# Folded norms and transposes on VectorE in a delta rule, activation tables by hand, and Newton steps on ScalarE

### What is the reference?

```python
def rmsnorm(x, w):
    y = xf * lax.rsqrt(jnp.mean(xf * xf, axis=-1, keepdims=True) + NORM_EPS)
...
def l2norm(t):
    return t * lax.rsqrt(jnp.sum(t * t, axis=-1, keepdims=True) + 1e-6)
...
    q = l2norm(q) * GDN_HEAD_K ** -0.5          # per head, 128 wide
    k = l2norm(k)
    kk = jnp.einsum('nbhtk,nbhsk->nbhts', kc, kc)
    a_mat = jnp.where(strict, bc[..., :, None] * kk * dec, 0.0)
    rhs = jnp.concatenate([kc * (bc * jnp.exp(gc))[..., None], vc * bc[..., None]], axis=-1)
    sol = lax.linalg.triangular_solve(a_mat, rhs, left_side=True, lower=True, unit_diagonal=True)
    ...
    qk = jnp.einsum('nbhtk,nbhsk->nbhts', qc, kc) * dec
    def step(state, inp):
        v_new = u_n - w_n @ state
        o = qg_n @ state + qk_n @ v_new
        state = gend_n * state + kdec_n^T @ v_new
...
    y = oh * lax.rsqrt(jnp.mean(oh * oh, axis=-1) + NORM_EPS) * w    # norm of each head's output
```

### What was edited?

The norm of k is folded into the solve: K is used as it stands; the squared length per token is summed from K's transposed copy (with no product of ones), and enters as a factor per token of A^T and of the new values, with its root in the right side. The norm of q is folded into the norm of the head's output: the squares of q, scaled by the norm's small constant, are added to those of the output before the sum by TensorE. Only A^T is built, not A. X's transpose is made by VectorE's transpose of 32x32 blocks in the levels in which X has blocks of at most 32; for the last level TensorE still makes it. ScalarE's tables are loaded by hand, one with logarithm and exponential, one with hyperbolic tangent and exponential. In the combine the Newton step moves from VectorE to ScalarE. Cut to its core:

```diff
-COL_EPS, COL_EPS4, COL_LNHQ, COL_LNGQ = range(4)
+COL_EPS, COL_EPS4, COL_LNHQ, COL_GO, COL_HALF, COL_1P5 = range(6)
...
+LN_EXP, TANH_EXP = "natural_log_exp_and_others", "exp_and_others"
...
# GpSimd
-                    t.wait("dx", g + 1)
-                    o = c4(gs(DEC, g))
-                    t.done(nc.gpsimd.affine_select(out=o, in_=o, compare_op=ALU.is_gt, ...), "dec")
...
# ScalarE, trunk
+            A, use = nc.scalar.activation, nc.scalar.preload_act_table_set
...
-                            for i in range(NG if l and g == 0 else 0):
-                                t.wait("pXT", 2 * (l - 1) + i + 1)
-                                t.done(A(gs(Y_, i), bank_at[("XT", l - 1, i)][:], ACT.Copy), "XT")
+                            for i in range(NG if l == 5 and g == 0 else 0):
+                                t.wait("pXT", i + 1)
+                                t.done(A(gs(Y_, i), bank_at[("XT", i)][:], ACT.Copy), "XT")
                     split(1)
+                    use(TANH_EXP)
                     project_out("F", "thF", H["kh"], ACT.Tanh, scale=0.5)
...
+                    use(LN_EXP)
                     t.done(A(H["lf"][:], H["kh"][:], ACT.Ln, ...), "lf")
+                    use(TANH_EXP)
...
-                        t.done(A(gs(tmp["q"], g), gs(conv["q"], g), ACT.Square), "sqc")
+                        t.done(A(gs(QSQ, g), gs(conv["q"], g), ACT.Square, scale=P * EPS ** 0.5), "sqc")
...
-                        t.done(A(gs(DEC, g), gs(DM, g), ACT.Exp, scale=-1.0), "dx")
-                        t.done(A(gs(tmp["k"], g), gs(conv["k"], g), ACT.Square), "sqc")
+                        t.done(A(gs(DECT, g), gs(DM, g), ACT.Exp), "dx")
+                    use(LN_EXP)
                     for g in range(NG):
                         t.done(A(gs(H["kh"], g), bank_at[("NH", g)][:], ACT.Ln, ...), "lnh")
-                    norms = [("k", 0), ("k", 1), ("q", 0), ("q", 1)]
-                    for m, (n_, g) in enumerate(norms):
-                        t.done(A(gs(tmp[n_], g), bank_at[("N", m)][:], ACT.Ln, bias=col(COL_EPS4)), "lnc")
-                    for m, (n_, g) in enumerate(norms):
-                        t.done(A(gs(tmp[n_], g), gs(tmp[n_], g), ACT.Exp, scale=-0.5, ...), "rc")
+                    for g in range(NG):
+                        t.wait("pKT", g + 1)
+                        t.done(A(gs(KSQ, g), bank_at[("KT", g)][:], ACT.Square), "ksq")
+                    t.wait("kss", 2)
+                    t.done(A(KN[:, K_HR], KN[:, K_SS], ACT.Ln, bias=col(COL_EPS4)), "kln")
+                    t.done(A(KN[:, K_HR], KN[:, K_HR], ACT.Exp, scale=0.5, bias=col(COL_HALF)), "khr")
...
+                    use(TANH_EXP)
-                    for g in range(NG):
-                        copies(g, "at", gs(AT_, g), bank_at[("AT", g)][:], need="pAT")
...
-                        t.done(A(VN[:, c % 2, :], bank_at[("VN", c)][:, 0:P], ACT.Copy), "vn")
+                        t.done(A(VN[:, c % 2, :], bank_at[("VN", c)][:, 0:P], ACT.Copy, scale=KN[:, K_W, c:c + 1]), "vn")
...
# VectorE, trunk
                                 t.done(merge(V, X_, g, l + 1, False, ...), "X")
+                                if l < 4:
+                                    t.wait("X", 2 * l + g + 1)
+                                    t.done(V.transpose(gs(Y_, g), gs(X_, g)), "yt")
...
-                    for m in range(4):
-                        t.wait("rc", m + 1)
-                        b, g = conv["kq"[m // 2]], m % 2
-                        t.done(V.tensor_tensor(gs(b, g), gs(b, g), gs(tmp["kq"[m // 2]], g), ALU.mult), "nrm")
+                    for g in range(NG):
+                        t.done(V.tensor_copy(c4(gs(Y_, g)), over_chunks(ident)), "eye")
+                    for g in range(NG):
+                        t.wait("ksq", g + 1)
+                        t.done(V.tensor_reduce(KN[:, K_SS, g * CPG:(g + 1) * CPG], c4(gs(KSQ, g)), AX.X, ALU.add), "kss")
+                    t.done(V.tensor_scalar(KN[:, K_SE], KN[:, K_SS], 4 * EPS, None, ALU.add), "kw")
+                    t.done(V.reciprocal(KN[:, K_R2], KN[:, K_SE]), "kw")
+                    t.done(V.tensor_tensor(KN[:, K_W], KN[:, K_R2], GC[:, KB], ALU.mult), "kw")
+                    t.done(V.tensor_scalar(KN[:, K_NW], KN[:, K_W], -1.0, None, ALU.mult), "kw")
+                    (RK and KDEC of both groups, moved up from behind the first merge)
                     for g in range(NG):
                         t.wait("pKK", g + 1)
                         t.wait("dec", g + 1)
                         for c in range(CPG * g, CPG * (g + 1)):
-                            last = V.scalar_tensor_tensor(ck(A_, c), ck(bank_at[("KK", g)], c % CPG), GC[:, KB, c:c + 1],
-                                                          ck(DEC, c), ALU.mult, ALU.mult)
-                        t.done(last, "A")
+                            last = V.scalar_tensor_tensor(ck(AT_, c), ck(bank_at[("KK", g)], c % CPG), KN[:, K_NW, c:c + 1],
+                                                          ck(DECT, c), ALU.mult, ALU.mult)
+                        t.done(last, "at")
-                        merge(V, X_, g, 0, False, half_data(gs(A_, g), 1, False))
                         t.done(merge(V, Y_, g, 0, True, half_data(gs(AT_, g), 1, True)), "xy")
+                        t.wait("xy", g + 1)
+                        t.done(V.transpose(gs(X_, g), gs(Y_, g)), "yt")
...
+                            t.done(V.tensor_tensor(gs(QSQ, 0), gs(QSQ, 0), gs(OSQ, 0), ALU.add), "osum")
...
# TensorE, trunk
-                            if l == 0 and g == 1:
-                                turned("KT", "kdec", conv["k"], groups=[1])
-                            for i in range(NG if l and g == 0 else 0):
+                            for i in range(NG if l == 5 and g == 0 else 0):
                                 t.wait("X", 2 * (l - 1) + i + 1)
                                 ... (TensorE's transposes of X)
-                            if l:
-                                t.wait("XT", 2 * (l - 1) + g + 1)
+                            if l == 5:
+                                t.wait("XT", g + 1)
+                            else:
+                                t.wait("yt", 2 * l + g + 1)
...
-                    for m, (n_, g) in enumerate((("k", 0), ("k", 1), ("q", 0), ("q", 1))):
-                        t.wait("sqc", (3 if n_ == "k" else 1) + g)
-                        t.done(mm(out[:], ones, gs(tmp[n_], g), start=True, stop=True), "pN")
+                    t.wait("c2", 2)
+                    turned("KT", "kdec", conv["k"])
                     project(6, "Gv", 1, "rawv")
-                    t.wait("nrm", 2)
-                    products("KK", "A", conv["k"], conv["k"])
-                    t.wait("nrm", 4)
+                    products("KK", "at", conv["k"], conv["k"])
                     products("QK", "qkd", conv["k"], conv["q"])
-                    turned("AT", "at", A_, need="A")
-                    turned("KT", "kdec", conv["k"], groups=[0])
...
# router and experts, ScalarE: one table each, loaded at the start
+            nc.scalar.preload_act_table_set(LN_EXP)
+            nc.scalar.preload_act_table_set(TANH_EXP)
...
# combine, VectorE
-                V.tensor_scalar(y(3), y(0), 1.0 / D, EPS, ALU.mult, ALU.add)
-                V.tensor_tensor(y(4), y(2), y(2), ALU.mult).then_inc(E["nt"], 1)
-                V.tensor_tensor(y(5), y(4), y(3), ALU.mult).then_inc(E["nt"], 1)
-                V.tensor_scalar(y(6), y(5), -0.5, 1.5, ALU.mult, ALU.add).then_inc(E["nt"], 1)
-                V.tensor_tensor(y(7), y(6), y(2), ALU.mult).then_inc(E["nt"], 1)
# combine, ScalarE
+            nc.scalar.preload_act_table_set(LN_EXP)
                 A(junk[:], ht[i][:], ACT.Square, accum_out=y(0)).then_inc(E["sq"], 1)
+                A(y(3), y(0), ACT.Identity, scale=1.0 / D, bias=...).then_inc(E["ln"], 1)
                 A(y(1), y(0), ACT.Ln, scale=1.0 / D, bias=...).then_inc(E["ln"], 1)
                 A(y(2), y(1), ACT.Exp, scale=-0.5).then_inc(E["r0"], 1)
+                A(y(4), y(2), ACT.Square).then_inc(E["nt"], 1)
+                A(y(5), y(4), ACT.Copy, scale=y(3)).then_inc(E["nt"], 1)
+                A(y(6), y(5), ACT.Identity, scale=-0.5, bias=...).then_inc(E["nt"], 1)
+                A(y(7), y(6), ACT.Copy, scale=y(2)).then_inc(E["nt"], 1)
```

More of the change, by code:

```diff
@@ L86, in constant_tables @@
     c[:, C_COL + COL_LNHQ] = math.log(0.5 * P ** -0.5)
-    c[:, C_COL + COL_LNGQ] = math.log(P ** -0.5)
+    c[:, C_COL + COL_1P5] = 1.5
+    c[:, C_COL + COL_GO] = 4 * P * EPS * EPS
+    c[:, C_COL + COL_HALF] = math.log(0.5)
     c[:, C_TOK:C_TOK + NT] = i[:, None] + P * np.arange(NT)[None, :]
@@ L103, in psum_banks @@
     level = lambda l: [(("A", l, g), None) for g in range(NG)]
-    solve = lambda l: [(("P", l, 0), None)] + [(("XT", l - 1, g), None) for g in range(NG if l else 0)] + \
+    solve = lambda l: [(("P", l, 0), None)] + [(("XT", g), None) for g in range(NG if l == 5 else 0)] + \
```

(102 more changed lines are left out.)

50 lines of the change are left out of this document (16 added, 34 removed).

### What does the profiler show before the change?

How to read it: one execution, slowest core, us unless ns; L and a number is a source line. 1 busy time by engine, 2 the same in 40 slices (tenths; PEclk the granted TensorE clock), 3 DMA queues, 4 the chain that set the end, 5 groups by cost and what they waited for, 6 DMA issues and landing times. The chain is left out here.

```text
span 2495.1 us, 38417 instructions
## 1 busy us (share of the span) xinstructions
PE 2222.5 (89%) x11930; PEld 1812.5 (73%) x11930; DVE 1489.8 (60%) x2567; ACT 1268.8 (51%) x1954; POOL 393.0 (16%) x380
## 2 busy tenths in 40 slices
PE   5999999999979999999999599983999999999940
PEld 3887887888857888878888578873777776666720
DVE  5554645536555536555455356666777776666748
ACT  5464444543654543645436344441666655555648
POOL 0211102002102002120020000001334322222300
PEclk9999999999989999999999899986999999999975
DMA  2101101011021011011010243424999999999968
GB/s 106 43 18 44 35 25 43 26 35 42 10 94 35 26 35 40 20 43 34 18 51 18 101 164 135 148 104 165 369 364 362 354 366 356 355 360 351 342 237 334
DMA packets 96412, 362.33 MB, mean 145 GB/s; under 512 B 18480, under 2 KB 34992, under 8 KB 71728
## 3 DMA queue, kind: packets, MB, share of 16 engines
q1 hardware_dynamic: 68656, 293.58, 32.5%
q0 software_dynamic: 20736, 41.99, 4.3%
q10 hardware_dynamic: 6912, 25.17, 2.5%
HBM read 327.11 MB, written 67.11 MB: 158 GB/s over the span
## 5 line engine op out<-in xcount | busy, mean ns | idle before, releaser
L896 PE MATMUL ps<-hT_hi,W_hi 128*128 128x512 f32 x1024 | 420.2, 410 | 15.4 <-issue 15.4
L898 PE MATMUL ps<-hT_hi,W_lo 128*128 128x512 f32 x1024 | 403.7, 394 | 2.2 <-issue 2.2
L897 PE MATMUL ps<-hT_lo,W_hi 128*128 128x512 f32 x1024 | 402.6, 393 | 0.0
L1739 DVE TENSOR_TENSOR e_w_lo<-e_wgu,e_w_hi 128x1024 fp32r<-128x1024 f32 x192 | 229.4, 1222 | 144.8 <-ACT e_w_hi L1685 138.7
L1685 ACT ACTIVATE e_w_hi<-e_wgu 128x1024 fp32r<-128x1024 f32 x192 | 196.7, 1055 | 194.4 <-DMA e_wgu<-in_w_up 133.2
L896 PEld LDWEIGHTS ps<-hT_hi,W_hi 128*128 128x128 f32 x1024 | 195.2, 191 | 56.3 <-issue 22.2
L1802 PE MATMUL e_gu<-e_w_hi,e_x_hi 128*128 128x512 f32 x512 | 227.3, 444 | 8.6 <-DVE e_x_lo L1746 8.6
L898 PEld LDWEIGHTS ps<-hT_hi,W_lo 128*128 128x128 f32 x1024 | 194.3, 190 | 46.1 <-issue 4.9
L897 PEld LDWEIGHTS ps<-hT_lo,W_hi 128*128 128x128 f32 x1024 | 195.1, 190 | 36.0 <-issue 1.9
L1804 PE MATMUL e_gu<-e_w_hi,e_x_lo 128*128 128x512 f32 x512 | 202.0, 395 | 0.0
L1803 PE MATMUL e_gu<-e_w_lo,e_x_hi 128*128 128x512 f32 x512 | 200.9, 392 | 0.0
(11 more groups left out here) (366 smaller groups left out, 4549.1 us busy)
## 6 DMA issues: line engine op xcount, KB each, us to landing
e_wgu<-in_w_gate SPq DMA_DIRECT2D x48, 1024.0 KB, 9.2
e_wgu<-in_w_up SPq DMA_DIRECT2D x48, 1024.0 KB, 21.2
e_wd<-in_w_down SPq DMA_DIRECT2D x48, 1024.0 KB, 15.9
W<-in_w_proj SPq DMA_DIRECT2D x65, 512.0 KB, 3.6
k_wgu<-in_w_gate SPq DMA_DIRECT2D x16, 1024.0 KB, 8.9
k_wgu<-in_w_up SPq DMA_DIRECT2D x16, 1024.0 KB, 20.8
k_wd<-in_w_down SPq DMA_DIRECT2D x16, 1024.0 KB, 15.6
c_y<-tmp_y SPq DMA_DIRECT2D x16, 1024.0 KB, 11.9
```

The lines of the kernel that those rows point to most:

```text
L896: mm(out, l_hi, r_hi, start=(k == 0), stop=False)
L897: mm(out, l_hi, r_lo, start=False, stop=False)
L898: return mm(out, l_lo, r_hi, start=False, stop=(k == KD - 1))
L1739: V.tensor_tensor(by_gate(part_of(w_lo, q)), raw_part(i, q), by_gate(part_of(w_hi, q)).bitcast(F32), ALU.subtract).then_inc(E["wlo"], 1)
```

### How fast was the old version?

| what | value |
|---|---|
| median of three runs | 2497.52 us |
| profiled execution, time and its span | 2496.72 us, 2495.1 us |
| busy: TensorE matmul, VectorE, ScalarE, GpSimd | 2222.5, 1489.8, 1268.8, 393.0 us |
| mean granted TensorE clock | 0.953 |
| table loads of ScalarE in one body of the trunk | 6 of 1.283 us |
| table loads at the router's lines L1276 and L1279 | 16 of 1.283 us at each |
| router: TensorE idle before L1494, released by VectorE's `r_xn` | 6.4 us in all |
| VectorE in a head: copy, product, merge of 512 columns; a tap of 1024 | 0.42, 0.68, 0.43; 1.28 us |
| combine: from one tile's first Newton step to the next tile's | 4.54 us |

### Faster or slower?

Run time went down by 2.8%.

The kernel after takes 2427.89 us (median of four runs, 2423.87 to 2432.09), the kernel before beside it 2497.32 us: a ratio of 0.9722, with a 95% interval of 0.9699 to 0.9745. That is 69 us less. The profiled execution of the kernel after took 2432.09 us with a span of 2430.4 us, 64.7 us under the span before, so it is one of the longer of the four.

The account below looks back on a forecast made before the run. The prediction took TensorE to bound the trunk, and VectorE and full DMA engines the combine. Savings of 54 us in the heads, 3 in the router and 7 in the combine sum to 64 us: 2434 us, between 2414 and 2458 us.

Parts of the forecast that it names:

- TensorE bounds the trunk, and what leaves it leaves the time: Trunk heads: 7.8 us of TensorE's instructions leave each head, 6.8 us net, as long as the other engines keep up.
- The rival: Trunk, activations put back: ScalarE's relief is what was won, about 5 us a head, up to 40 us; no chance given.
- A level of the solve (one doubling of the blocks of the triangle's inverse) costs 3.9 us, and a transpose on VectorE 0.6 us: Solve in each head: VectorE needs 3.4 us a level, TensorE 3.6, so levels of 3.9 us; transposes estimated at 0.6 us.
- 54 us for eight heads: Trunk: a net saving of 6.8 us a head, 54 us for eight heads.
- Tables are worth 3 us, in the router: Router: two table loads a tile go, but TensorE idles only 6.4 us for the normed rows, so 3 us.
- Table loads in a head stay at six: Trunk heads: ScalarE's table loads per head stay at six.
- 7 us in the combine, by the Newton step, held back by the loads: Combine: Newton steps take 0.83 of VectorE's 4.54 us a tile, 13 us for 16 tiles; full DMA engines leave 7 us.
- The sum, 2434 us: Whole kernel: 54 + 3 + 7 = 64 us less, 2434 us, between 2414 and 2458 us; faster 0.94.
- The forecast's strongest way to the other side: Solve: VectorE's transpose costs 2 us, a level 6.5 us instead of 4.5, time 2533 us; chance of slower 0.05.

### Why was the prediction right, and where its terms were not?

The main cause is that TensorE bounds the heads of the trunk, and the change takes instructions from it that other engines do in their idle time or that need not be done. The second cause, worth more than a quarter of the gain, is that ScalarE's table loads go from stretches in which TensorE has nothing to do. Three measurements add up to nearly the whole gain of 69.4 us: VectorE's transposes alone, on the kernel before, give 21.0 us; the four products with ones (which made the norms of q and k), put back alone into the kernel after, cost 27.6 us; the activation tables loaded by hand, alone on the kernel before, give 19.9 us. Together 68.5 us. They were measured on two different kernels (taken out of the kernel after, the transposes are worth 19.4 us), so the sum is good to a few microseconds only. The turning of the solve's matrix A, 0.9 us a head, was not tried alone; the longer turn of the loop, 0.91 us a head, takes as much again.

- **TensorE bounds the trunk, and what leaves it leaves the time** (forecast: 7.8 us a head leave it, 6.8 us net). This held, for the products in full and for the transposes in about seven tenths (3.5 us a head leave, 2.4 to 2.6 us come). With only the products put back the kernel took 2455.44 us instead of 2427.89 us, 3.4 us a head, which is just what they take of TensorE in the trace (3.45 us). With the solve's matrix X turned by TensorE again it took 2447.33 us. The rival, that ScalarE's relief was what counted, fell: eight activations a head put back in the place of the old ones, 34 us of ScalarE's time in all, cost 4.1 us, with single runs that overlap. The forecast's own arithmetic has a slip: levels of 3.9 us where TensorE needs 3.6 us give back 1.2 us, so that 7.8 us would leave 6.6 us and not 6.8 us.
- **A level of the solve (one doubling of the blocks of the triangle's inverse) costs 3.9 us, and a transpose on VectorE 0.6 us** (forecast). A transpose of 512 columns takes 0.71 us and the next instruction starts 0.64 us after it; the levels with large blocks take 3.71 us instead of 4.5 us. But the first level takes 5.48 us, since there the making of A^T, the merge and the transpose stand in series for each group (a bubble of 1.44 us), and the second 4.19 us. The mean of the five is 4.16 us. The forecast took that bubble for one of about 1 us that replaces the old wait of 1.22 us; it is 1.65 us in two parts, and in two of the eight heads the granted clock fell to 1.2 GHz right behind it, where 16 products took 3.1 to 3.2 us instead of 2.0 us. The Trainium skill, page "VectorE: DVE Perf Modes", section "The three transpose paths", says that VectorE transposes 32x32 blocks only, each by itself. By that page the trick holds just as long as X has blocks of at most 32, which is how the kernel uses it; no run here tries it with larger ones, the last level has TensorE's transposes in all of them.
- **54 us for eight heads** (forecast). The heads gave less and the number was met by something else. In the fourth head, between the products with ones and the end of the solve, 6.94 us go, but 0.91 us come back at the turn to the next head, where the output's norm now waits for the addition of q's squares on VectorE. That is 6.0 us; the mean step from head to head fell by 5.6 us (162.8 to 157.1 us), 45 us for eight heads. The trunk's last solve nevertheless ends 54.6 us sooner. With nothing but the tables by hand the old kernel's trunk ended 8.4 us sooner, at unchanged head steps (162.9 us). These come from the norm phases ahead of the two halves, where a table load stood between every logarithm and exponential, and which had no term in the sum; they leave 46 us for the heads.
- **Tables are worth 3 us, in the router** (forecast). This is the step that failed: with nothing but the tables by hand the old kernel went from 2498.1 to 2478.3 us, 19.9 us. By the traces they gave 8.4 us up to the end of the trunk, 8.2 us more up to the end of the router's tables, and 4.4 us in the combine (the stretch between, in which only one load changed, was 2.9 us longer). The forecast counted TensorE's one wait of 6.4 us in the router only, and there it was close: it fell to 2.2 us. It left out the other stretches in which TensorE has nothing to do and the chain runs over ScalarE: the norm phases, and the last tile of the combine, where two loads of 1.28 us stand one behind the other on the way to the end. Some 4 us of the router's share were not traced to a place.
- **Table loads in a head stay at six** (forecast). They went to seven: the compiled program has one more, ahead of the first activation of the loop body (line L450 of the kernel after, eight loads). No wait of TensorE is put down to it in the trace, and ScalarE idles 4.3 us soon behind it.
- **7 us in the combine, by the Newton step, held back by the loads** (forecast). The combine gave 5.5 us (80.3 to 74.8 us), and the limit was rightly named: the DMA engines are full, and VectorE, down from 4.54 to 3.71 us a tile, waits 0.8 to 1.6 us for the loads of the later tiles. But the move of the Newton step is only about 1.1 us of it: with the step back on VectorE and the tables by hand the combine took 75.9 us, and so it did in the old kernel with the tables by hand alone.
- **The sum, 2434 us** (forecast). The measured 2427.9 us lie 6 us below and well inside 2414 to 2458 us. That it came so close is in part luck: two terms were too large (heads 54 for 46, Newton 7 for 1) and one far too small (tables 3 for 20), and these errors went against each other. The four runs of the kernel after spread over 8 us, and with them the mean granted clock: 2423.87 and 2424.01 us at 0.957 and 0.955, 2431.76 and 2432.09 us at 0.951 and 0.952. The traces also spread between the router's tables and the first addition of the combine (695 to 703 us in all kernels), a stretch in which nothing was changed but one table load. What makes these spreads was not tried.
- **The forecast's strongest way to the other side**, a transpose that costs 2 us, did not come: it costs 0.71 us. VectorE has only 0.30 us left in such a level, though, for two transposes; by that, as an estimate, each could have been 0.15 us longer before it cost time.

### What carries over to other kernels?

When one engine runs through without a wait, price a change by that engine's instructions: four products came back with just their own 3.4 us a head, of 3.5 us of transposes 2.4 to 2.6 us came, and 34 us of work on another engine were worth 4 us. But make the list of stretches first, and ask in each one which engine bounds it: short phases in which the main engine idles (a norm ahead of a loop, the last tile of a stage) are where a table load of 1.28 us counts, and here the tables gave 20 us of 69. When work is moved off an engine, look for the new chain at the ends of the loop body, where an added small instruction stands in front of the first engine again.

### What did the runs show of the hardware?

- A table load of ScalarE takes 1.283 us, and with it the step from the logarithm to the exponential takes 1.61 us instead of 0.32 us, so that a switch costs 1.29 us and nothing more. The Trainium skill, page "ScalarE: Activation LUTs", section "What ACT_TABLE_LOAD costs", gives 1283 ns for the load, with which the trace agrees, and about 1380 ns of drain on top, which these traces do not show; the measurement decides.
- By the Trainium skill, page "ScalarE: Activation LUTs", section "Table sets: the hidden batching unit", the set `natural_log_exp_and_others` has both functions, so a logarithm followed by an exponential needs no switch. The automatic placement switched at every one of them all the same (16 and 16 loads in the combine, 16 and 16 in the router of the kernel before); the loads by hand took that away.
- VectorE's transpose of 128x512 in fp32 takes 0.71 us, hardly more than a product of the same size (0.68 us), while a merge by mask of half as many elements takes 0.68 to 0.74 us with blocks of one or two columns and 0.39 to 0.45 us with blocks of four or more.
- Full DMA engines (share 1.01 to 1.03) hid an improvement of 0.83 us a tile on VectorE almost wholly: 16 tiles would give 13 us, and about 1.1 us came.
- TensorE's granted clock fell to 1.2 GHz right behind an idle gap of 1.44 us in two of eight heads, and the 16 products behind it took 3.19 and 3.07 us instead of 2.01 us. In the other six the same gap was followed by the full clock.
